# Post-norm sums taken by token: the reciprocals behind the output projection and the first down projection come back through a product

## The chip, the core and the metric

The kernel runs on one core of a Trainium2 chip. The metric is device time in microseconds. Matrix products run on TensorE (PE in the rows, its weight loads PEld), elementwise work on VectorE (DVE) and ScalarE (ACT), some squares are summed on GpSimd (POOL), and SyncE (SP) issues the weight transfers.

## The reference

Two transformer blocks run one after the other on 256 tokens of width D = 1024, the second with 16 meta tokens in front (272). What the change touches, cut from the reference:

```
def rms_norm(x, g):
    return x * lax.rsqrt(jnp.mean(x * x, axis=-1, keepdims=True) + EPS) * g
...
mix_x = concat([att_x, ml_x]) @ w_out
x = x + gt_m * rms_norm(mix_x, g_post_mix)                       # post-norm 1
fx = swiglu(modulate(rms_norm(x, g_pre_ffn), sh_f, sc_f), w_ffn_in, w_ffn_out)
x = x + gt_f * rms_norm(fx, g_post_ffn)                          # post-norm 3
...
h = h + 0.5 * swiglu(rms_norm(h, ffn1_norm), w_gate, w_up, w_down)     # gu1, dn1
... mixing ...
h = h + 0.5 * swiglu(rms_norm(h, ffn2_norm), w_gate, w_up, w_down)     # gu2, dn2
out = rms_norm(h, final_norm)
```

`modulate(h, shift, scale)` is h * (1 + scale) + shift. All tensors are float32.

## The kernel before, in words

Activations lie with features on the 128 partitions: 8 tiles k of 128 features by 256 (or 272) tokens. Every weight matrix streams through a ring of four slots, `raw[:, j]`. ScalarE copies a slot rounded into `hi[:, j]` and VectorE subtracts into `lo[:, j]` (`split` on both engines, lines 633 and 1203). TensorE makes each product as three (`split_mm`, lines 2121 to 2123): high weights by high activations, high weights by low activations, low weights by high activations. The phases in order are the input projections, `wout` (output projection), `gu0` and `dn0` (gate and up, and down projection of the first block), `gu1`, `dn1`, the projections and mixing of the second block, `wout2`, `gu2`, `dn2`. A gate-and-up phase has 11 iterations of four slots: slots 0 and 1 are the gate pair, 2 and 3 the up pair; a down phase has 4 iterations. `acc` and `wk` are the four accumulator banks each of PSUM. The order of each engine's work is written out by hand, with semaphores between engines.

**Post-norms 1 and 3** (`sum_squares` on TensorE, `norm_rms` on ScalarE, `post_norm` on VectorE). ScalarE squares the projection into `sq`, GpSimd adds up 6 or 7 of the 8 tiles, and TensorE sums over features with a matrix of ones as weights, so that the sum of each token stands on all 128 partitions, 256 columns wide (lines 2167 and 2171). ScalarE takes the root of 128x256 (`rms`, line 704), VectorE the reciprocal of 128x256 (`inv`, line 1261). Then VectorE goes tile by tile: `scaled` (Y times gain times inv, line 1662), `added` (to the residual R, line 1667), and, after ScalarE's rounded copy `n_high` (line 1017), `lower` (`n_low`, line 1707). TensorE starts the next gate-and-up phase with tile 0 as soon as its `n_low` is there, and follows tile by tile (`gate_up`, steps `PACED`). Meanwhile `keep_clock` (line 2607) issues products of 512 columns that nobody reads: 7 in post-norm 1, 16 in post-norm 3. In post-norm 1 TensorE also makes the late modulation columns (`ada_late`, line 2203; `ada_turn`, line 2211), which VectorE adds in between (`modulated_gain`, lines 1651 and 1654).

**The last norm** of the kernel already has the other form: `sq` as the weights and one column of ones as the moving operand (lines 2862 and 2866), so that the sums stand token by token on the partitions in two columns; root and reciprocal of 128x2 (lines 1186 and 2104); the identity scaled by each reciprocal into `xg` (line 2106); and one product of ones by `xg` (line 2870), which puts the reciprocals along the row on all partitions, in PSUM.

**The shift in gu0.** The first four iterations (`RAW_ITS`) run before the modulation is applied to all tokens. Two extra columns T and T+1 of `mH` and `mL` hold the shift, so their products are 258 wide; VectorE copies column T of the result to `bcol` (lines 1758 and 1764) and adds it.

**Evacuation in gu1 and gu2** (`gate_up_scaled`, VectorE): `sg` (gate pair times inv, line 1723, frees banks 0 and 1, ScalarE then applies silu), `hbuf` (up pair times sg, line 1731, frees banks 2 and 3), `g_low` (line 1734, after ScalarE's `g_high`). `pipeline` interleaves these with the splits of the next slots: iteration 0 is peeled, a loop follows, and the splits for the next phase come at the end as `behind` says.

## Time and profile before

| | us |
|---|---|
| median of 3 runs (lowest, highest) | 961.43 (961.24, 961.76) |
| profiled execution, its time | 963.83 |
| profiled execution, its span | 962.1 |
| PE busy | 947.8 (99%) |
| PEld busy | 879.4 (91%) |
| DVE busy | 635.6 (66%) |
| ACT busy | 495.6 (52%) |
| POOL busy | 68.3 (7%) |

The span is the first to the last instruction of the profiled execution; its time holds 1.7 us around that. Times in the rows are microseconds from the span's start. Matmuls are pipelined: a row's duration is longer than the distance to the next start, so the rate of TensorE is read from start to start. A matmul of float32 operands that are not rounded takes two passes and counts two in the rows (x8 for four products).

### The profile page before, as it was taken

Reading aid. Unit: us, or ns where it says so; the run is one execution under the profiler, and the core shown is the slowest. Engines: PE = TensorE matmul, PEld = TensorE weight load, DVE = VectorE, ACT = ScalarE, POOL = GpSimd, SP = SyncE. Lnnn points to the kernel's source line nnn. Section 1 sums busy time; section 2 is a strip of 40 time slices with the busy share of each in tenths; the row PEclk is TensorE's granted clock in tenths of the full one; section 3 lists DMA queues with packets and bytes.
Section 4 is the critical chain, followed back from the end, with each engine's and each line's share of the span. In section 5 each row is a group of like instructions: output and inputs, shape, how many; then the busy total and the mean of one; then the engine's idle time right before and its main releaser. Section 6 shows DMA issues by size and latency. Waiting matters only on the chain.

```text
span 962.1 us, 19333 instructions
## 1 busy us (share of the span) xinstructions
PE 947.8 (99%) x7543; PEld 879.4 (91%) x7543; DVE 635.6 (66%) x976; ACT 495.6 (52%) x760; POOL 68.3 (7%) x100
## 2 busy tenths in 40 slices
PE   8999999999999999999999999999999999999997
PEld 3776778899999999899999999999999999999996
DVE  4888887689655664765555646665778766665654
ACT  3765647656544543454444534645565654544540
POOL 0012002100000021000000000200120100000000
PEclk9999999999999999999999999999999999999998
DMA  9972437527766795266666744663445557667741
GB/s 361 400 262 89 132 132 237 162 85 217 265 190 191 219 289 148 77 197 175 175 176 191 216 120 132 212 191 110 120 144 160 170 175 220 195 187 225 211 120 44
DMA packets 189187, 176.12 MB, mean 183 GB/s; under 512 B 7312, under 2 KB 177824, under 8 KB 188752
## 3 DMA queue, kind: packets, MB, share of 16 engines
q1 hardware_dynamic: 183456, 154.29, 53.1%
q0 software_dynamic: 4960, 17.64, 5.2%
q10 hardware_dynamic: 720, 3.49, 0.9%
q8 instruction: 34, 0.56, 0.2%
q14 instruction: 17, 0.14, 0.1%
HBM read 174.32 MB, written 1.05 MB: 182 GB/s over the span
## 4 chain that ended last, share of the span: by engine, by line
PE 89%; DVE 7%; ACT 2%; issue 1%; POOL 0%; DVEq 0%; ACTq 0%; POOLq 0%
PE acc L2121 24%; PE acc L2122 23%; PE acc L2123 23%; PE acc L2514 2%; DVE lo L1203 1%; PE acc L2217 1%; PE acc L2319 1%; PE acc L2321 1%; PE acc L2320 1%; PE wk L2180 1%; PE wk L2121 1%; PE acc L2250 1%; PE wk L2123 1%; PE wk L2122 1%; PE wk L2250 1%
## 5 line engine op out<-in xcount | busy, mean ns | idle before, releaser
L1203 DVE TENSOR_TENSOR lo<-raw,hi 128x1024 fp32r<-128x1024 f32 (+1 forms) x259 | 331.8, 1288 | 208.1 <-ACT hi L633 207.8
L633 ACT ACTIVATE hi<-raw 128x1024 fp32r<-128x1024 f32 (+1 forms) x260 | 283.4, 1099 | 146.8 <-PE acc L2123 142.5
L2121 PE MATMUL acc<-n_high,hi 128*128 128x272 f32 (+3 forms) x792 | 227.5, 287 | 0.7 <-DVE hbuf L1731 0.4
L2122 PE MATMUL acc<-n_low,hi 128*128 128x272 f32 (+3 forms) x792 | 224.4, 283 | 0.0
L2123 PE MATMUL acc<-n_high,lo 128*128 128x272 f32 (+3 forms) x792 | 224.3, 283 | 0.0
L2121 PE MATMUL acc<-mixH,hi 128*128 128x256 f32 x624 | 174.4, 279 | 0.6 <-DVE gab L1960 0.5
L2122 PE MATMUL acc<-mixL,hi 128*128 128x256 f32 x624 | 173.5, 278 | 0.0
L2123 PE MATMUL acc<-mixH,lo 128*128 128x256 f32 x624 | 173.5, 278 | 0.0
L2121 PEld LDWEIGHTS acc<-n_high,hi 128*128 128x128 f32 (+1 forms) x792 | 148.8, 188 | 3.2 <-issue 1.4
L2121 PE MATMUL acc<-g_high,hi 128*128 128x256 f32 (+1 forms) x528 | 149.5, 283 | 0.0
L2123 PE MATMUL acc<-g_high,lo 128*128 128x256 f32 (+1 forms) x528 | 149.4, 283 | 0.0
L2122 PE MATMUL acc<-g_low,hi 128*128 128x256 f32 (+1 forms) x528 | 149.3, 283 | 0.0
L2122 PEld LDWEIGHTS acc<-n_low,hi 128*128 128x128 f32 (+1 forms) x792 | 148.6, 188 | 0.5
L2123 PEld LDWEIGHTS acc<-n_high,lo 128*128 128x128 f32 (+1 forms) x792 | 148.7, 188 | 0.2
L2121 PEld LDWEIGHTS acc<-mixH,hi 128*128 128x128 f32 x624 | 117.2, 188 | 1.5 <-DVE gab L1960 0.8
L2123 PEld LDWEIGHTS acc<-mixH,lo 128*128 128x128 f32 x624 | 118.2, 189 | 0.0
L2122 PEld LDWEIGHTS acc<-mixL,hi 128*128 128x128 f32 x624 | 117.2, 188 | 0.0
L2123 PEld LDWEIGHTS acc<-g_high,lo 128*128 128x128 f32 x528 | 100.7, 191 | 0.0
L2121 PEld LDWEIGHTS acc<-g_high,hi 128*128 128x128 f32 x528 | 99.3, 188 | 0.2 <-DVE lo L1203 0.2
L2122 PEld LDWEIGHTS acc<-g_low,hi 128*128 128x128 f32 x528 | 99.2, 188 | 0.0
L578 POOL TENSOR_TENSOR sq<-sq 128x256 f32<-128x256 f32 (+1 forms) x28 | 25.5, 909 | 476.1 <-ACT sq L935 424.7
L935 ACT ACTIVATE sq<-R (+3 forms) x36 | 15.9, 440 | 57.0 <-DVE R L1827 49.3
(436 smaller groups left out, 1244.6 us busy)
## 6 DMA issues: line engine op xcount, KB each, us to landing
raw<-in_w_in SPq DMA_DIRECT2D x52, 512.0 KB, 3.7
raw<-in_w_ffn_in SPq DMA_DIRECT2D x44, 512.0 KB, 4.5
raw<-in_ffn_w_gate SPq DMA_DIRECT2D x44, 512.0 KB, 3.9
raw<-in_ffn_w_up SPq DMA_DIRECT2D x44, 512.0 KB, 3.8
raw<-in_ffn_w_down SPq DMA_DIRECT2D x32, 704.0 KB, 4.6
stage<-in_w_late POOLq DMA_DIRECT2D x24, 512.0 KB, 5.0
raw<-in_w_ffn_out SPq DMA_DIRECT2D x16, 704.0 KB, 5.4
raw<-in_w_out SPq DMA_DIRECT2D x16, 512.0 KB, 3.9
```

The costliest lines, as they stand in the source:

```text
L578: ins = pool.tensor_tensor(sq[:, 0, 0:width], sq[:, 0, 0:width], sq[:, k, 0:width], ALU.add)
L633: act.activation(hi[:, j, 0:width], raw[:, j, 0:width], ACT.Copy).then_inc(hi_ready, 1)
L935: act.activation(sq[:, k, 0:width], R[:, k, t0:t0 + width], ACT.Square).then_inc(sq_ready, 1)
L1203: dve.tensor_tensor(lo[:, j, 0:width], raw[:, j, 0:width], hi[:, j, 0:width].bitcast(F32), ALU.subtract).then_inc(lo_ready, 1)
L2121: pe.matmul(out_, wH, xH, start=start, stop=False)
L2122: pe.matmul(out_, wH, xL, start=False, stop=False)
L2123: return pe.matmul(out_, wL, xH, start=False, stop=stop)
L2180: ins = pe.matmul(SLAB_BANK[n][32 * kk:32 * kk + 32, :], silu_c[:, 4 * q + kk, :], SLAB_MEM[n][2 * q + kk // 2][:, 512 * (kk % 2):512 * (k ...
L2217: pe.matmul(acc[:, 0, 0:width], cink[:, 0, 0, 0:P], cink.rearrange("p a b t -> p (a b t)")[:, 0:width], start=True, stop=True)
L2250: ins = pe.matmul(bank[:, T * m:T * m + T], ws[:, j, w], xs[:, k, 0:T], start=k == 0 and m == 0 and n == 0, stop=k == KD - 1 and n == 2, s ...
L2319: pe.matmul(out_, n5H[:, k, rows], hi[:, k // 2, w], start=k == 0, stop=False)
L2514: ins = pe.matmul(out_, ws[:, j, w], xs[:, k, :], start=k == 0 and m == 0 and n == 0, stop=k == KD - 1 and n == 2, skip_group_check=True)
```

## The change

- `sum_by_token` and `inv_along_row` take the place of `sum_squares` in post-norms 1 and 3. ScalarE's root and VectorE's reciprocal there work on 128x2, and VectorE scales the identity twice into `xg`. The reciprocals along the row stand in PSUM, bank 1 of `acc` (`POST_INV`), and `scaled` reads them from there.
- `keep_clock` issues 6 in place of 7 in post-norm 1, and 4 + 8 in place of 16 in post-norm 3. The wait for banks 0 and 1 (`set_free`) moves ahead of the row product.
- `mH` column T holds the rounded shift and `mH` column T+1 its remainder; `mL` has no extra columns, so the middle of the three products is 256 wide in the four first iterations of gu0. `bcol` becomes the sum of two columns.
- VectorE's order in gu1 and gu2: in iteration 0 `hbuf` goes ahead of the split of slot 2; in the loop `sg` goes ahead of the split of slot 1; at the end the split of slot 1 of the next phase goes ahead of `hbuf` and `g_low`.
- Semaphore counts follow (`sums_of`, `ginv_ready`).

The diff, cut to its core:

```diff
+        def sums_of(n):
+            return n + 2 + (n > 1) + (n > 3)
+        POST_INV = acc[:, 1, 0:T]
...
             def norm_rms(n, width):
-                act.wait_ge(ssq_ps, n + 2)
+                act.wait_ge(ssq_ps, sums_of(n))
+                if n in (1, 3):
+                    act.activation(rms[:, 0:2], wk[:, 0:2, 0], ACT.Sqrt, bias=EPS, scale=1.0 / D).then_inc(rms_ready, 1)
...
# VectorE, pipeline
                 if peel:
                     split(first + 1, 1, width)
                     evac(0, 1)
-                    split(first + 1, 2, width)
+                    if shifted:
+                        split(first + 1, 2, width)
+                    else:
+                        evac(0, 3, lambda: split(first + 1, 2, width))
...
                         for j in range(4):
                             split(first + i, j, width)
-                            evac(i - 1, j)
+                            evac(i - 1, {0: 1, 1: 0}.get(j, j) if peel else j)
...
             def post_norm(n, gain, lower, width):
-                norm_inv(n, T)
+                norm_inv(n, 2)
+                for h in range(2):
+                    ins = dve.tensor_scalar(xg[:, 0, P * h:P * h + P], ident, inv[:, h:h + 1], None, ALU.mult)
+                ins.then_inc(ginv_ready, 1)
+                dve.wait_ge(ssq_ps, sums_of(n) + 1)
                 def scaled(k):
                     dve.scalar_tensor_tensor(out=Y[:, k, :], in0=Y[:, k, :], scalar=gmod[:, k, gain:gain + 1],
-                                             in1=inv[:, 0:T], op0=ALU.mult, op1=ALU.mult).then_inc(y_scaled, 1)
+                                             in1=POST_INV, op0=ALU.mult, op1=ALU.mult).then_inc(y_scaled, 1)
...
# VectorE, gate_up_scaled
                                           ALU.mult).then_inc(acc_free[1], 1)
+                        if meanwhile:
+                            meanwhile()
                         dve.wait_ge(gh_ready, COUNT[name] * f + i + 1)
...
-                pipeline(name, 1024, evac, ahead, peel=True, behind=((0,), (), (), (1, 2, 3)))
+                pipeline(name, 1024, evac, ahead, peel=True, behind=((0,), (1,), (), (2, 3)))
...
-                    dve.tensor_copy(bcol[:, 0:2, :], src[:, :, T:T + 1])
+                    dve.tensor_reduce(bcol[:, 0:2, :], src[:, :, T:T + 2], mybir.AxisListType.X, ALU.add)
...
# TensorE
                 pe.matmul(out_, wH, xH, start=start, stop=False)
-                pe.matmul(out_, wH, xL, start=False, stop=False)
+                pe.matmul(out_[:, 0:xL.shape[-1]], wH, xL, start=False, stop=False)
...
+            def sum_by_token(n, beside=lambda: None):
+                pe.wait_ge(*SUM_READY[n - 1])
+                for h in range(2):
+                    pe.matmul(wk[:, h, 0:1], sq[:, 0, P * h:P * h + P], ones[:, 0:1], start=True, stop=False)
+                beside()
+                for k in range(SUMMED[n - 1], KD):
+                    pe.wait_ge(*squared(n, k))
+                    for h in range(2):
+                        ins = pe.matmul(wk[:, h, 0:1], sq[:, k, P * h:P * h + P], ones[:, 0:1], start=False, stop=k == KD - 1)
+                ins.then_inc(ssq_ps, 1)
+
+            def inv_along_row(n):
+                pe.wait_ge(ginv_ready, n // 2 + 1)
+                pe.matmul(POST_INV, ones, xg[:, 0, 0:T], start=True, stop=True).then_inc(ssq_ps, 1)
...
-            sum_squares(1, T, lambda: ada_late(2))
+            sum_by_token(1, lambda: ada_late(2))
             ada_late(3)
+            set_free(0, USE["gu0"])
+            inv_along_row(1)
             ada_turn(0)
             ada_turn(1)
-            set_free(0, USE["gu0"])
-            keep_clock("gu0", acc[:, 0, :], 7)
+            keep_clock("gu0", acc[:, 0, :], 6)
...
-            sum_squares(3, T)
-            keep_clock("gu1", acc[:, 3, :], 16)
+            sum_by_token(3)
+            set_free(0, USE["gu1"])
+            keep_clock("gu1", acc[:, 3, :], 4)
+            inv_along_row(3)
+            keep_clock("gu1", acc[:, 3, :], 8)
```

Two places where the order of instructions moves.

TensorE in post-norm 1, from the last product of `wout` to the first of `gu0`, before (`wk<-sq,cst` is the sum of squares, `cst` holds the ones, `late_b` the late modulation weights, `row` its rows being turned to columns):

```order
L2514 MATMUL acc<-mixH,lo 128x256
L2167 MATMUL wk<-sq,cst 128x256
L2203 MATMUL wk<-late_b,silu_c 32x512 x4
L2171 MATMUL wk<-sq,cst 128x256 x2
L2203 MATMUL wk<-late_b,silu_c 32x512 x4
L2211 MATMUL wk<-cst,row 128x1 x8
L2607 MATMUL acc<-hi 128x512 x7
L2121 MATMUL wk<-n_high,hi 128x258
```

and in the change:

```order
L2548 MATMUL acc<-mixH,lo 128x256
L2184 MATMUL wk<-cst,sq 128x1 x2
L2237 MATMUL wk<-late_b,silu_c 32x512 x4
L2189 MATMUL wk<-cst,sq 128x1 x4
L2237 MATMUL wk<-late_b,silu_c 32x512 x4
L2195 MATMUL acc<-xg,cst 128x256
L2245 MATMUL wk<-cst,row 128x1 x8
L2642 MATMUL acc<-hi 128x512 x6
L2138 MATMUL wk<-n_high,hi 128x258
```

The sums are two products of one column where one of 256 columns stood, and a product of 256 columns that waits for VectorE stands ahead of the turned rows and the clock products.

VectorE at the end of gu2 (the last gate pair, up pair and `g_low`) and the first splits for dn2 (slots of 1408), before:

```order
L1203 TENSOR_TENSOR lo<-raw,hi 128x1408
L1723 TENSOR_TENSOR sg<-acc,inv 128x2x256
L1731 TENSOR_TENSOR hbuf<-acc,sg 128x2x256
L1734 TENSOR_TENSOR g_low<-hbuf,g_high 128x512
L1203 TENSOR_TENSOR lo<-raw,hi 128x1408 x3
```

and in the change:

```order
L1212 TENSOR_TENSOR lo<-raw,hi 128x1408
L1738 TENSOR_TENSOR sg<-acc,inv 128x2x256
L1212 TENSOR_TENSOR lo<-raw,hi 128x1408
L1746 TENSOR_TENSOR hbuf<-acc,sg 128x2x256
L1751 TENSOR_TENSOR g_low<-hbuf,g_high 128x512
L1212 TENSOR_TENSOR lo<-raw,hi 128x1408 x2
```

The split of slot 1 moved from behind `g_low` to ahead of `hbuf`.

## Rows read from the trace of the kernel before

**Rows 1.** The page, part 1: busy us (share of the span) and instructions.
```profile
PE 947.8 (99%) x7543; PEld 879.4 (91%) x7543; DVE 635.6 (66%) x976; ACT 495.6 (52%) x760; POOL 68.3 (7%) x100
```
**Rows 2.** The waits of PE: engine line waited for: us in total, times, longest.
```profile
PE wk L2121 <- DVE n_low L1707: 1.7, 4, 0.8
```
**Rows 3.** Timeline, post-norm 1: start us, us, engine, line, operation, [idle before <-releaser].
```profile
192.88 1.75 DVE L1261 RECIPROCAL inv<-rms 128x256 f32<-128x256 f32 x1
...
193.35 1.95 PE L2211 MATMUL wk<-cst,row 128*128 128x1 f32 x16
195.16 1.86 PE L2607 MATMUL acc<-hi 128*128 128x512 f32 x7
197.35 0.36 PE L2121 MATMUL wk<-n_high,hi 128*128 128x258 f32 x1 [0.32 <-DVE n_low L1707]
```
**Rows 4.** Timeline, post-norm 3, between dn0 and gu1.
```profile
387.67 0.70 PE L2171 MATMUL wk<-sq,cst 128*128 128x256 f32 x2
...
388.88 1.75 DVE L1261 RECIPROCAL inv<-rms 128x256 f32<-128x256 f32 x1 [3.09 <-ACT rms L704]
390.67 0.48 DVE L1662 SCALAR_TENSOR_TENSOR Y<-Y,gmod,inv 128x256 f32<-128x256 f32 x1
...
392.85 0.37 PE L2121 MATMUL wk<-n_high,hi 128*128 128x272 f32 x1 [0.84 <-DVE n_low L1707]
```
**Rows 5.** Timeline, the last norm, which has the new form already.
```profile
953.62 0.61 PE L2866 MATMUL wk<-cst,sq 128*128 128x1 f32 x4
...
954.26 0.17 ACT L1186 ACTIVATE rms<-wk 128x2 f32<-128x2 f32 x1 [0.69 <-PE wk L2866]
954.47 0.17 DVE L2104 RECIPROCAL inv<-rms 128x2 f32<-128x2 f32 x1 [1.35 <-ACT rms L1186]
954.67 0.48 DVE L2106 TENSOR_SCALAR xg<-cst,inv 128x128 f32<-128x128 f32 x2
...
955.21 0.70 PE L2870 MATMUL wk<-xg,cst 128*128 128x256 f32 x2 [0.18 <-DVE xg L2106]
955.94 2.21 DVE L2111 TENSOR_TENSOR Y<-Y,wk 128x512 f32<-128x512 f32 x4 [0.79 <-PE wk L2870]
...
958.07 0.47 DVE L2113 SCALAR_TENSOR_TENSOR Y<-R,vec,wk 128x256 f32<-128x256 f32 x1
```
**Rows 6.** Stretches of PEld: us, busy (instructions), granted clock, DMA share, GB/s.
```profile
212.00:242.00 30.00, 30.00 (x250) 1.00 0.65 194
260.00:310.00 50.00, 50.00 (x426) 1.00 0.60 182
...
800.00:850.00 50.00, 50.00 (x442) 1.00 0.69 199
900.00:950.00 50.00, 50.00 (x426) 1.00 0.45 129
```
**Rows 7.** Timeline, gu1, end of the second gate pair and start of the up pair.
```profile
410.88 0.66 ACT L1004 ACTIVATE sg<-sg 128x544 f32<-128x544 f32 x1 [1.49 <-DVE sg L1723]
...
412.52 1.23 DVE L1203 TENSOR_TENSOR lo<-raw,hi 128x1024 fp32r<-128x1024 f32 x1 [1.67 <-ACT hi L633]
413.66 0.72 DVE L1731 TENSOR_TENSOR hbuf<-acc,sg 128x544 f32<-128x544 f32 x1
...
413.75 0.28 PE L2123 MATMUL acc<-n_high,lo 128*128 128x272 f32 x1
414.43 0.39 PE L2121 MATMUL acc<-n_high,hi 128*128 128x272 f32 x1 [0.40 <-DVE hbuf L1731]
```
**Rows 8.** Timeline, end of gu2 and start of dn2.
```profile
889.88 0.69 DVE L1731 TENSOR_TENSOR hbuf<-acc,sg 128x512 f32<-128x512 f32 x1 [3.60 <-PE acc L2123]
...
891.88 6.34 DVE L1203 TENSOR_TENSOR lo<-raw,hi 128x1408 fp32r<-128x1408 f32 x4
...
893.30 0.28 PE L2123 MATMUL acc<-g_high,lo 128*128 128x256 f32 x1
...
893.55 0.19 PEld L2121 LDWEIGHTS acc<-g_high,hi 128*128 128x128 f32 x1 [0.17 <-DVE lo L1203]
```

More of the change, by code:

```diff
@@ L701, in norm_rms @@
             def norm_rms(n, width):
-                act.wait_ge(ssq_ps, n + 2)
-                act.activation(rms[:, 0:width], wk[:, 0, 0:width], ACT.Sqrt, bias=EPS,
-                               scale=1.0 / D).then_inc(rms_ready, 1)
+                act.wait_ge(ssq_ps, sums_of(n))
+                if n in (1, 3):
+                    act.activation(rms[:, 0:2], wk[:, 0:2, 0], ACT.Sqrt, bias=EPS, scale=1.0 / D).then_inc(rms_ready, 1)
+                else:
+                    act.activation(rms[:, 0:width], wk[:, 0, 0:width], ACT.Sqrt, bias=EPS,
+                                   scale=1.0 / D).then_inc(rms_ready, 1)
             def slab_row(n):
@@ L1028, in _ @@
                     act.wait_ge(half_done, 8)
-                    act.activation(mH[:, :, T:T + 2], mods[:, 24:32, 0:1].broadcast_to([P, KD, 2]), ACT.Copy).then_inc(nh_ready, 1)
+                    act.activation(mH[:, :, T:T + 1], mods[:, 24:32, 0:1], ACT.Copy).then_inc(nh_ready, 1)
             norm_rms(1, T)
@@ L1184, in _ @@
             pipeline("dn2", SLOT, evac_dn(KD, T, 0), None, True)
-            act.wait_ge(ssq_ps, 9)
+            act.wait_ge(ssq_ps, sums_of(7))
             act.activation(rms[:, 0:2], wk[:, 0:4:3, 0], ACT.Sqrt, bias=EPS, scale=1.0 / D).then_inc(rms_ready, 1)
@@ L1212, in pipeline @@
                     evac(0, 1)
-                    split(first + 1, 2, width)
+                    if shifted:
+                        split(first + 1, 2, width)
+                    else:
+                        evac(0, 3, lambda: split(first + 1, 2, width))
                     if shifted:
@@ L1216, in pipeline @@
                     else:
-                        evac(0, 3)
                         split(first + 1, 3, width)
@@ L1719, in gate_up_scaled, with evac @@
             def gate_up_scaled(name, f, width, ahead):
-                def evac(i, j):
+                def evac(i, j, meanwhile=None):
                     if j == 1:
@@ L1763, in raw_inner @@
                     multiplied(name, i, 3)
-                    dve.tensor_copy(bcol[:, 2:4, :], acc[:, 2:4, T:T + 1])
+                    dve.tensor_reduce(bcol[:, 2:4, :], acc[:, 2:4, T:T + 2], mybir.AxisListType.X, ALU.add)
                     dve.wait_ge(lo_ready, 4 * (BASE[name] + i) + 5)
@@ L1834, in _ @@
                     dve.wait_ge(nh_ready, 17)
-                    dve.tensor_tensor(mL[:, :, T:T + 2], mods[:, 24:32, 0:1].broadcast_to([P, KD, 2]),
-                                      mH[:, :, T:T + 2].bitcast(F32), ALU.subtract).then_inc(nl_ready, 1)
+                    dve.tensor_tensor(mH[:, :, T + 1:T + 2], mods[:, 24:32, 0:1],
+                                      mH[:, :, T:T + 1].bitcast(F32), ALU.subtract).then_inc(nl_ready, 1)
             def modulated(k):
@@ L2107, in _ @@
             ins.then_inc(ginv_ready, 1)
-            dve.wait_ge(ssq_ps, 10)
+            dve.wait_ge(ssq_ps, sums_of(7) + 1)
             token_inv = wk[:, 1, 0:T]
@@ L2566, in gate_up @@
             def gate_up(name, t0, width, behind, first, steps, operands=(mH, mL), later=None):
-                xs = (lambda k: operands[0][:, k, t0:t0 + width], lambda k: operands[1][:, k, t0:t0 + width])
+                low = T if width == T + 2 else width
+                xs = (lambda k: operands[0][:, k, t0:t0 + width], lambda k: operands[1][:, k, t0:t0 + low])
                 g = BASE[name]
@@ L2747, in linear_roots @@
             def linear_roots():
-                pe.wait_ge(ginv_ready, 1)
+                pe.wait_ge(ginv_ready, 3)
                 for n in range(4):
@@ L2868, in _ @@
             keep_clock("dn2", acc[:, 1, :], 3)
-            pe.wait_ge(ginv_ready, 2)
+            pe.wait_ge(ginv_ready, 4)
             pe.matmul(wk[:, 1, 0:T], ones, xg[:, 0, 0:T], start=True, stop=True).then_inc(ssq_ps, 1)
```

## The prediction, made before the change was run

> **What bounds the kernel.** I read the shares first. PE and its weight loads are busy for 947.8 of 962.1 us, VectorE 66%, ScalarE 52% [rows 1]. So time can come only from two things: the places where TensorE stands still or makes products that nobody reads, and the rate at which its passes follow each other. The largest wait of PE inside the work that the change touches is the one for `n_low`: 1.7 us in four waits [rows 2]. The timeline then shows single places. In post-norm 1 TensorE turns rows and makes seven clock products until 197.03 and then waits 0.32 for VectorE [rows 3]. In post-norm 3 a chain runs from the sum at 387.67 over root and reciprocal to the first product at 392.85 [rows 4]. In gu1 the second up pair begins late by one `hbuf` [rows 7]. At dn2's second slot PE waits 0.17 for a `lo` [rows 8]. Last, the rate. A stretch of weight loads gives it as length over count: 30.00/250 = 0.1200 us per pass of 258 columns, 50.00/426 = 0.1174 per pass of 256 columns, and, also at 256 columns, 50.00/442 = 0.1131 [rows 6]. All four stretches have granted clock 1.00, the 2.4 GHz level, so the two rates at one width aren't the clock, and not the DMA share either: the wide spacing comes at a share of 0.60 and at 0.45, the close one at 0.69. I don't know what sets it. It matters below.
>
> **The time the sum starts from.** The profiled execution took 963.83, which is 2.40 above the median of 961.43. I take the differences from its rows and set their sum against both. A measurement of this kernel tells 0.2%, 1.9 us, from no change: under 959.5 is faster, over 963.4 slower.
>
> **Post-norm 1: -0.1.** On VectorE the reciprocal falls from 1.75 [rows 3] to 0.17 for 128x2, two `xg` of 0.48 together and the row product follow [rows 5]. From reciprocal to the first use of the product the last norm takes 955.94 - 954.47 = 1.47. That alone, with a root that is shorter too, would bring `n_low` some 0.5 forward. But the wait it removes is 0.32 [rows 3], and PE's queue gets longer: the row product costs 0.70, and one clock product less gives back 0.25 (seven take 1.86, [rows 3], a little over their spacing). The sums are even: where a product of 256 columns took two passes and 0.70 [rows 4], two products of one column take four passes and 0.61 [rows 5]. PE is at the turned rows at 193.35 [rows 3]; VectorE would have `xg` at about that time, so little waiting is added. Queue: 197.03 + 0.6 - 0.25 = 197.4 at worst, and 0.1 to 0.2 less as the row product overlaps the passes around it. I take 197.25 for 197.35. Bounds: -0.5, the VectorE chain decides, to +0.3, the row product waits and all behind it is late (turned rows, hence VectorE's late gains, hence `n_low`).
>
> **The narrower product in gu0: -0.3.** 8 tiles x 4 outputs x 4 iterations = 128 middle products go from 258 to 256 columns. By the rates 0.1200 and 0.1174 [rows 6] that is 128 x 0.0026 = 0.33; by columns alone 0.1200 x 2/258 x 128 = 0.12. VectorE's sum of two columns for a copy is eight small instructions beside a PE that is full: nothing. Uncovered it would be 1.4 at the very most, eight instructions at 0.17, the nearest small one [rows 5], and each takes the place of another such.
>
> **Post-norm 3: -0.7.** Here PE has no other work and the whole chain is on the path. Before, from the last sum to the first scaled tile: 390.67 - 387.67 = 3.00 [rows 4]. The new form with the same sizes, last sum to first use of the row: 955.94 - 953.62 = 2.32 [rows 5]. Difference 0.68. The first product of gu1 should come 4.5 us after the last sum's start instead of 5.18. Four clock products, 1.0 us, lie between sum and row product, where the chain needs 955.21 - 953.62 = 1.59: they end in time. Eight more, 2.0, lie behind it and end before `n_low`, some 2.2 later, as 392.85 - 390.67 shows. Bounds: -0.4, if the clock products hold the row product up by one of their lengths, to -0.9, if the tiles behind the first come earlier as well.
> `scaled` now reads its reciprocals from PSUM, eight times. The row with such an operand takes 0.47 [rows 5], the one from SBUF 0.48 [rows 4]: no cost.
> The Trainium skill (Perfetto Trace Analysis, Optimizing Scalar/DVE Operations) states for VectorE a data-access overhead per instruction of about 60 ns on SBUF and 125 ns on PSUM. By that figure the eight would take 8 x 0.065 = 0.5 longer, an estimate; this case's two rows disagree with it.
>
> **VectorE's order in gu1: -0.6.** PE started the second up pair at 414.43, where the pass before began at 413.75 [rows 7]: 0.68 for a spacing of about 0.12, so 0.56 lost. `hbuf` waited behind the `lo` of 412.52 to 413.66, though `sg` was ready at 411.54 [rows 7]. With `hbuf` first it ends near 412.3. The `lo` behind it ends near 413.75, just as PE comes to it: what is late next, and I count it as nothing; its bound is the 0.56 coming back. gu2 gains about 0.1 at most at its same place, left out. In the loops, `sg` ahead of the split of slot 1: the split then ends some 0.7 later but PE wants it only a pair later, so nothing.
>
> **Start of dn2: -0.25.** PE's second slot waits for the `lo` that ends about 893.50 [rows 8]: four in a row take 6.34, so 1.6 each, from 891.88. VectorE had stood idle for 3.60 before `hbuf` at 889.88 [rows 8]. In the change that split stands in this idle time and ends before `hbuf`. The step of 0.25 from 893.30 to 893.55 goes down to 0.113, and the refilling behind it, about 0.1, goes too. Of what is moved, `hbuf` could start late only if the split began within 1.6 of 889.88; 3.60 idle excludes that.
>
> **The rate in dn2: -2.1.** dn2 began at the close spacing of gu2 [rows 6] (the third row) and ran at the wide one behind this very gap, to its end (fourth row of the same group). It has 22 tiles x 8 outputs x 3 = 528 passes, 33 of them in the first slot, so 495 from 893.30 on: 495 x (0.1174 - 0.1131) = 2.1. I assume that the gap threw it over, and that without a gap it stays close. The only evidence is that the step stands exactly there. Bounds: 0, the spacing has another cause, and -2.1.
>
> **Sum.** -0.1 - 0.3 - 0.7 - 0.6 - 0.25 - 2.1 = -4.05: profiled 959.8, median **957.3** (961.43 - 4.05, rounded down with gu2's 0.1). Its own range is 956.3 to 958.3, from the bounds of the small terms.
>
> **Rivals.**
> *The rate is not won (0.25).* Wide spacing may belong to dn2 and not to the gap: for it speaks that 256-wide stretches elsewhere stay wide with no gap at all, as at 260 to 310 [rows 6]. Then -1.95, time 959.4; half of this case lies under 959.5.
> *The rate is won elsewhere too (0.07).* If the first narrower products or a smoother post-norm put the later part of gu0 and dn0 into the close spacing, the roughly 1200 passes there (from about 245 to 387 at 0.1174) x 0.0043 = 5.2 come on top: 952.1.
> *The rate is lost (0.05), the slower side.* The gu2 loop runs close [rows 6] from before 800. If the new order of VectorE's work, or a stall where `sg` now delays the split of slot 1, throws it over as dn2 was, some 1020 passes (from about 778 to 893 at 0.1131) x 0.0043 = 4.4 are paid and dn2's 2.1 isn't won: 961.43 - 1.95 + 4.4 = 963.9. It decides at one gap of PE of about 0.2 us in that loop; against it, the split has about 3 us of slack there, of which VectorE's idle 3.60 before `hbuf` [rows 8] is a sample.
> *PSUM operands cost (0.05).* VectorE's pace sets the first tiles in both post-norms. Instructions of one size with a PSUM operand do differ, 0.69 for `hbuf` [rows 8] and 2.21/4 = 0.55 for `Y` [rows 5], both 128x512. If half of those 0.14 fell on each of the eight in post-norm 3, they come late in a row, +0.5: 957.8. Against it speak 0.47 and 0.48 at the very size. The Trainium skill's rule named above would bring the same.
> *The change doesn't do what it says (0.03).* Post-norm 1's row product waits on its queue and post-norm 3's clock products hold up the other, both at their bounds with no rate won: -0.1 + 0.4 + 0.3 + 2.1 = 2.7 less gain, 960.1.
>
> **How the numbers follow.** Forecast 0.55, rivals 0.25, 0.07, 0.05, 0.05, 0.03. Under 959.5: 0.55 + half of 0.25 + 0.07 + 0.05 = 0.80; over 963.4: 0.05; the rest 0.15. The range leaves out 952.1 and 963.9 and reaches a little over 959.4 and 960.1 above, and below the forecast's own 956.3 by the further bounds of post-norm 1 and 3: 955.6 to 960.3.
>
> **What would show it.** Right: the first gu1 product 4.5 after the last sum of dn0; no row of idle time at gu1's second up pair; no `lo` before PE at dn2's second slot; x442 in a 50 us stretch of weight loads in dn2; x251 or x252 for 30 us in gu0's first iterations. Wrong: x426 still in dn2 without a gap (the rate's cause is another), fewer than x442 in the gu2 loop (the slower side), or `Y` rows of over 0.52 in post-norm 3 (PSUM costs).

## The result, and the profile after

The changed kernel took 953.26 us, the median of 13 runs (952.24 to 956.05); the kernel before 961.43 (954.76 to 969.89, 13 runs). The ratio is 0.9926 with a 95% interval of 0.9903 to 0.995. In two later sets on other chips it was 0.9954 (0.9927 to 0.9981) and 0.9954 (0.9932 to 0.9975). It is faster, by 0.5 to 0.7%, more than the forecast's 0.43%, and outside its range. In this set the kernel before scatters over 15 us and the changed one over 4 (over 6.7 in the second set); that scatter turns out to be the heart of the matter.

The page of the changed kernel, part 1, with the span:

```profile
span 950.7 us, 19356 instructions
...
PE 936.4 (98%) x7552; PEld 870.2 (92%) x7552; DVE 633.2 (67%) x980; ACT 496.8 (52%) x760; POOL 68.9 (7%) x100
```

The profiled execution took 952.44 for 963.83. To see where the 11.4 us went I cut both traces at the same instructions, at the first pass of a phase each time (a pass is one product of TensorE; gu2 is counted from the pass behind its sum of squares):

| from first pass to first pass, us | before | after | difference | forecast |
|---|---|---|---|---|
| up to the last pass of wout | 189.66 | 188.51 | -1.15 | 0 |
| post-norm 1 (last pass of wout to first of gu0) | 7.69 | 7.54 | -0.15 | -0.1 |
| gu0, first four iterations | 48.35 | 47.40 | -0.95 | -0.3 |
| gu0 later and dn0 (to its last pass) | 141.22 | 135.90 | **-5.32** | 0 |
| post-norm 3 (last pass of dn0 to first of gu1) | 5.95 | 5.32 | -0.63 | -0.7 |
| gu1 | 134.17 | 133.57 | -0.60 | -0.6 |
| gu2 | 111.83 | 111.72 | -0.11 | -0.1 |
| dn2 (to its last pass) | 62.16 | 59.73 | **-2.43** | -2.35 |

The first row is not the change's. Of its 1.15, 0.57 lie between the first pass of `wout` and its last, where TensorE's granted clock differs; the same stretch of PE before, and in the changed kernel:

```profile
153.00:159.00 6.00, 6.00 (x32) 0.72 0.74 244
153.00:159.00 6.00, 5.67 (x43) 1.00 0.81 277
```

Over all 18 profiles of this document twelve have 0.69 to 0.72 in this stretch, and the last pass of `wout` then comes at 189.1 to 191.3; six have 1.00, and it comes at 188.1 to 188.7. Both kinds of kernel are in both groups (e2, with the old post-norms, has 1.00; e13, the changed kernel again, has 0.72), so this is another thing that differs between executions of one program. The other 0.58 arose earlier; the first twelve products of the program already took 8.15 before and 7.02 after.

Post-norm 3, timeline of the changed kernel, which answers to [rows 4]:

```profile
380.10 0.61 PE L2189 MATMUL wk<-cst,sq 128*128 128x1 f32 x4
380.56 1.18 PE L2642 MATMUL acc<-hi 128*128 128x512 f32 x4
380.74 0.17 ACT L711 ACTIVATE rms<-wk 128x2 f32<-128x2 f32 x1 [0.42 <-PE wk L2189]
381.01 0.17 DVE L1272 RECIPROCAL inv<-rms 128x2 f32<-128x2 f32 x1 [2.64 <-ACT rms L711]
381.75 0.70 PE L2195 MATMUL acc<-xg,cst 128*128 128x256 f32 x2
...
382.49 0.48 DVE L1677 SCALAR_TENSOR_TENSOR Y<-Y,gmod,acc 128x256 f32<-128x256 f32 x1 [0.79 <-PE acc L2195]
...
384.67 0.36 PE L2138 MATMUL wk<-n_high,hi 128*128 128x272 f32 x1 [0.38 <-DVE n_low L1722]
```

The first product of gu1 comes 384.67 - 380.10 = 4.57 behind the start of the last sums, where it was 5.18. `scaled` reads its reciprocals from PSUM in 0.48, as it did from SBUF.

gu1's second gate pair and up pair, VectorE and TensorE, which answers to [rows 7]:

```profile
403.42 0.72 DVE L1746 TENSOR_TENSOR hbuf<-acc,sg 128x544 f32<-128x544 f32 x1 [0.78 <-PE acc L2140]
404.31 1.23 DVE L1212 TENSOR_TENSOR lo<-raw,hi 128x1024 fp32r<-128x1024 f32 x1 [0.17 <-ACT hi L639]
405.54 0.28 PE L2140 MATMUL acc<-n_high,lo 128*128 128x272 f32 x1
405.69 0.36 PE L2138 MATMUL acc<-n_high,hi 128*128 128x272 f32 x1
```

`hbuf` is first, and of the wait of 0.56 only 405.69 - 405.54 - 0.12 = 0.03 is left: the `lo` behind it ends at 405.54, just as PE comes. The pass after it comes 0.20 later and not 0.12, so a hitch of 0.1 in all remains.

End of gu2 and start of dn2, VectorE, which answers to [rows 8]; the split of slot 1 lies ahead of `hbuf`:

```profile
879.38 1.63 DVE L1212 TENSOR_TENSOR lo<-raw,hi 128x1408 fp32r<-128x1408 f32 x1 [1.97 <-ACT hi L639]
881.01 0.69 DVE L1746 TENSOR_TENSOR hbuf<-acc,sg 128x512 f32<-128x512 f32 x1
```

The rate, stretches of PEld as in [rows 6]: gu0's first iterations, gu0 later, gu1, gu2, dn2.

```profile
212.00:242.00 30.00, 30.00 (x254) 1.00 0.70 209
260.00:310.00 50.00, 50.00 (x443) 1.00 0.66 197
...
420.00:470.00 50.00, 50.00 (x407) 1.00 0.63 181
...
800.00:850.00 50.00, 50.00 (x443) 1.00 0.67 190
885.00:935.00 50.00, 50.00 (x443) 1.00 0.50 145
```

dn2 is close, as forecast (443 for 426), and so is gu0 later, 443 where [rows 6] has 426. That second step is the 5.32 of the table. gu0's first iterations have 254 where the forecast named 251 or 252.

### The profile page after: what moved, and what is told of

It reads as the page before. It is cut to its first block, busy times and chain, and to the rows that moved or that the text cites. A ratio compares the mean times of both kernels' runs of the same rounds, so it can differ in the third digit from the quotient of the medians.

```text
span 950.7 us, 19356 instructions
## 1 busy us (share of the span) xinstructions
PE 936.4 (98%) x7552; PEld 870.2 (92%) x7552; DVE 633.2 (67%) x980; ACT 496.8 (52%) x760; POOL 68.9 (7%) x100
## 4 chain that ended last, share of the span: by engine, by line
PE 86%; DVE 8%; ACT 3%; issue 1%; DMA 1%; SPq 1%; DVEq 0%; ACTq 0%
PE acc L2138 24%; PE acc L2139 23%; PE acc L2140 23%; DVE lo L1212 2%; PE acc L2548 1%; DMA slab_hi<-in_w_ada 1%; PE acc L2353 1%; ACT hi L639 1%; PE acc L2355 1%; PE acc L2354 1%; PE acc L2284 1%; PE wk L2138 1%; PE wk L2139 1%; PE wk L2140 1%; PE wk L2284 1%
## 5 line engine op out<-in xcount | busy, mean ns | idle before, releaser
L2139 PE MATMUL acc<-n_low,hi 128*128 128x272 f32 (+2 forms) x792 | 224.2, 283 | 0.0
```

The costliest lines, as they stand in the source:

```text
L2139: pe.matmul(out_[:, 0:xL.shape[-1]], wH, xL, start=False, stop=False)
```

## The experiments

I call a stretch close at 113.3 ns a pass and wide at 117.8 (256 columns); at 272 columns the two levels turned out to be 123.3 and 126.7. These are means over a stretch, from the starts of its passes.

### The same kernels again, and the narrower product alone

e1 is the kernel before, e4 the changed kernel, both unaltered. e2 has of the diff only this, with the columns of mH and mL that belong to it:

```diff
-                pe.matmul(out_, wH, xL, start=False, stop=False)
+                pe.matmul(out_[:, 0:xL.shape[-1]], wH, xL, start=False, stop=False)
...
-                    dve.tensor_copy(bcol[:, 0:2, :], src[:, :, T:T + 1])
+                    dve.tensor_reduce(bcol[:, 0:2, :], src[:, :, T:T + 2], mybir.AxisListType.X, ALU.add)
```

and e3 is the changed kernel with just this taken back.

> The kernel before once more, unchanged. Theory A (the spacing of a long stretch of 256-wide passes follows from the program: the same program gives the same spacing): gu0 later and dn0 wide again, 426 weight loads in 50 us, dn2 wide again behind a gap of about 0.25 at its second slot, device time within 1 us of 961.4. Theory B (the spacing is drawn anew in each execution, by the moment at which a stretch starts): one or more of these stretches has 442 in 50 us here, and the time is lower by 5.2 for gu0 and dn0 and by 2.1 for dn2.

> The kernel before with the narrower middle product of gu0 alone (256 columns in place of 258, the remainder of the shift beside it in mH). Theory N (the 258, 256, 258 mixture is what lets the 256-wide passes behind it fall into the close spacing): gu0 later and dn0 at 442 in 50 us, about 5.8 us faster than before, dn2 unchanged. Theory P (the post-norms' new timing did it): gu0 later and dn0 stay at 426, 0.3 to 0.6 us faster. Theory B (drawn in each execution): either, and the timed rounds scatter by about 5 us.

> The changed kernel with the narrower product taken back (258 columns in all three products, shift in mH and mL as before). Theory N: gu0 later and dn0 wide, 426 in 50 us, about 5.8 us slower than the changed kernel, so 4 to 5 under the kernel before less dn2's 2.4: some 3.5 to 4 us faster than before. Theory P: they stay at 442, 0.3 to 0.6 slower than the changed kernel. Theory B: scatter of about 5 us among its rounds.

> The changed kernel once more. Theory A: 442 weight loads in 50 us in gu0 later, dn0, gu2 and dn2, time near 953. Theory B: at least one of these stretches at 426 in some execution, times scattering by 2 to 5 us.

| | gu0, first four | gu0 later, dn0 | post-norm 3 | gu1 | dn2 | time, us (runs) |
|---|---|---|---|---|---|---|
| before | 48.35 | 141.22 | 5.95 | 134.17 | 62.16 | |
| e1, before again | 48.33 | **135.90** | 5.95 | 134.16 | **59.98** | 956.95 (1) |
| e2, narrower product | 47.63 | 135.90 | 5.95 | 134.17 | 59.99 | 956.37 (12) |
| e3, without it | 48.12 | 141.22 | 5.33 | 133.59 | 59.73 | 958.56 (12) |
| after | 47.40 | 135.90 | 5.32 | 133.57 | 59.73 | 953.26 (13) |
| e4, after again | 47.40 | 135.90 | 5.32 | **136.71** | 59.73 | 954.51 (10) |

Stretches of PEld in e1, gu0 later, dn0, gu2 and dn2:

```profile
260.00:310.00 50.00, 50.00 (x443) 1.00 0.64 193
330.00:370.00 40.00, 40.00 (x354) 1.00 0.83 258
800.00:850.00 50.00, 50.00 (x443) 1.00 0.67 192
890.00:940.00 50.00, 50.00 (x443) 1.00 0.54 159
```

The very program that was wide in gu0 later and in dn2 is close in both here, at the same granted clock. Theory A has fallen, and with it my reading of [rows 8]: e1 has the same gap at dn2's second slot and stays close behind it (the wait of 0.17 in the second line):

```profile
888.62 0.28 PE L2123 MATMUL acc<-g_high,lo 128*128 128x256 f32 x1
888.87 0.19 PEld L2121 LDWEIGHTS acc<-g_high,hi 128*128 128x128 f32 x1 [0.17 <-DVE lo L1203]
```

What differs is small: from the first pass behind the gap to the next it is 226 ns in the kernel before, which then runs wide, and 222, 224 and 223 in e1, e2 and e6, which stay close. With one wide case that is a hint and not a rule.

e4 shows the same in the other direction, in a place nobody had looked at. Its gu1 and dn1 ran wide, here in two stretches of PEld, where the changed kernel's first profile has 407:

```profile
420.00:470.00 50.00, 50.00 (x396) 1.00 0.61 177
530.00:580.00 50.00, 50.00 (x397) 1.00 0.53 151
```

The short phases, on the other hand, agree between executions of one form to 0.1 us or better (e14, below, is the one exception). So each part's own worth can be read without the scatter: the narrower product 48.34 - 47.63 and 48.12 - 47.40, 0.7 both ways, twice the forecast's 0.3.

The whole times say how much hangs on it. Without the narrower product the changed kernel's ratio to the kernel before is 1.0005 (0.9976 to 1.0033) in e3 and 1.0003 (0.9972 to 1.0035) in e14, so nothing is measurable; with the narrower product alone, e2, it is 0.9976 (0.9955 to 0.9998).

### Shifting the phase

If a level is locked by the moment at which a stretch starts, a product of another width must be able to move it. e5, in the changed kernel:

```diff
+                    w = SCAN[name][j]
+                    pe.matmul(acc[:, 1, 0:w], hi[:, j, 0:P], hi[:, j, 0:w], start=True, stop=True)
                     for kk in range(HALF):
```

> The changed kernel with one more product, which nobody reads, at the head of every slot of dn0, dn1 and dn2: 258, 262, 266, 270 columns in the four slots of dn0, 276, 284, 292, 300 in dn1, 274, 280, 290, 300 in dn2, each four times. Theory G (the spacing is locked by the few nanoseconds at which a stretch starts, and one product of another width moves it): the 33 passes behind a product of a given width have the same spacing in all four iterations, and some widths give the close and others the wide one, at 256 columns 113.3 and 117.8 ns. Theory H (the level is a condition of the whole execution or of the phase of the program, such as memory traffic, and not of the start): all slots of a phase alike, whatever the width. Under H the time is that of the changed kernel plus 48 products at about 0.12, 5.8 us.

The unread products in dn2, from the timeline of TensorE; 33 passes lie between two of them:

```profile
893.99 0.29 PE L2652 MATMUL acc<-hi 128*128 128x290 f32 x1
897.87 0.30 PE L2652 MATMUL acc<-hi 128*128 128x300 f32 x1
901.89 0.29 PE L2652 MATMUL acc<-hi 128*128 128x274 f32 x1
905.78 0.29 PE L2652 MATMUL acc<-hi 128*128 128x280 f32 x1
```

Behind 290 a slot takes 897.87 - 893.99 = 3.88, behind 300 it takes 4.02, behind 274 again 3.89. The 33 passes behind 300 were wide in all four iterations, 117.8 ns, and the product of 274 brought them back to 113.3 the three times that it came behind them. All of dn0 (258 to 270 columns) and of dn1 (276 to 300) was at the lower level. Theory G stands: one product of other length can switch the level, and the same length in the same place does the same each time. Theory H (memory traffic, a condition of the execution) falls.

### One part of VectorE's order at a time

e6 puts `behind` back as it was, e8 the peeled iteration, and e7 is the kernel before with the new order alone. e8, and e15 below, is

```diff
-                    if shifted:
-                        split(first + 1, 2, width)
-                    else:
-                        evac(0, 3, lambda: split(first + 1, 2, width))
+                    split(first + 1, 2, width)
...
+                        evac(0, 3)
                         split(first + 1, 3, width)
```

and e6

```diff
-                pipeline(name, 1024, evac, ahead, peel=True, behind=((0,), (1,), (), (2, 3)))
+                pipeline(name, 1024, evac, ahead, peel=True, behind=((0,), (), (), (1, 2, 3)))
```

> The changed kernel with the split of slot 1 of dn2 put back behind hbuf and g_low. By the rows: a gap of 0.22 to 0.25 at dn2's second slot, dn2's first to last pass 59.98 where the spacing is close (59.73 without the gap), 62.16 where it is wide. Theory G: gu2 itself stays close, and behind the gap either may come; wide if the distance over the gap is 0.226, close if it is 0.222 or 0.224. The theory of the forecast (the gap always throws it over): wide.

> The kernel before with VectorE's new order in gu1 and gu2 alone. From first pass to first pass: gu1 133.6 for 134.17, gu2 111.72 for 111.83, dn2 59.73 for 59.98 or 62.16, the two post-norms and the raw part of gu0 as before (7.69, 5.95, 48.34). gu0 later and dn0 with the 258-wide product ahead of them: by theory N either level may come (one close, two wide so far); 135.9 or 141.2.

> The changed kernel with the peeled iteration of gu1 and gu2 as before (hbuf behind the split of slot 2). gu1 134.1, half a microsecond more than 133.57. Theory G adds: the stall of 0.5 behind the second gate pair gives gu1 a new start at 272 columns, so that it comes to 123.3 ns even where it began at 126.7, as in the last run of the changed kernel, which stayed at 126.7 through gu1 and dn1 and lost 5 us.

e6: dn2 59.98, the gap is back, and what follows it is close; the theory of the forecast is refuted again (e1, e2 and now e6). It had 953.34 (10 runs). e7: gu1 133.62, gu2 111.73, dn2 59.73, post-norms 7.69 and 5.94, as expected; gu0 later was close this time. Its ten runs lie between 954.0 and 967.3, ratio 1.0001 (0.9967 to 1.0034): beside this scatter a gain of 0.9 can't be seen. e8 had 954.55 (10 runs), ratio 0.994 (0.9913 to 0.9968): gu1 134.16, and it began wide (126.7 ns in its first 58 passes) and was close (123.3) behind the stall, through to the end of dn1.

That is a possible price of the stall's removal. In 18 profiles gu1's first unbroken stretch began wide in 8, and the start alone tells it: the first two passes stand 327 or 328 ns apart in those eight, 329 to 333 in the ten others. Where the old order's stall of 0.5 followed (e2, e8), the rest was close. In the new order it stayed wide in all four that had nothing else in the way (e4, e9, e10, e14): 3.1 us in gu1 and 1.7 in dn1.

### Does the narrower product set the level behind it?

> The changed kernel with dn0 and dn2 unrolled. Each has eight trials: an unread product of 258, 264, 270, 276, 282, 288, 294 or 300 columns, then one slot of 33 passes in a mixture, then a slot of 256-wide passes alone, whose spacing is read. The mixture is 258, 258, 258 columns in dn0 (as gu0's first iterations were before) and 258, 256, 258 in dn2 (as they are in the change). Theory N (the narrower middle product makes what follows close): behind 258, 256, 258 all eight read 113.3 ns, behind 258, 258, 258 some read 117.8. The theory that the mixture has no hand in it: both read alike, all close, or wide in as many of the one as of the other.

> The same with the mixtures exchanged (258, 256, 258 in dn0 and 258, 258, 258 in dn2) and other shifts: 256, 260, 266, 272, 278, 284, 292, 298 columns. Theory N: all eight of dn0 at 113.3 ns, some of dn2 at 117.8. If the phase of the program decides and not the mixture, dn2's eight are close as well, or the wide ones stand in the same phase as in the run before.

```diff
...
+                        pe.matmul(acc[:, 1, 0:w], hi[:, j, 0:P], hi[:, j, 0:w], start=True, stop=True)
+                    nH, nL = MIXED[name] if j % 2 == 0 else (T, T)
```

The order of the trials in e9's dn2 is visible in four stretches of PEld of equal length: the 256-wide slot behind the shift of 276, the mixture and the 256-wide slot of 282, and the next mixture:

```profile
919.20:922.70 3.50, 3.50 (x33) 1.00 0.70 206
923.10:926.60 3.50, 3.50 (x31) 1.00 0.68 200
927.10:930.60 3.50, 3.50 (x31) 1.00 0.74 211
931.20:934.70 3.50, 3.50 (x31) 1.00 0.00 0
```

The third is the wide one, 31 where the first has 33. In so short a stretch the count is coarse (the mixtures have 31 as well); from the starts of its passes the third runs at 117.8 ns. Behind 258, 258, 258 all sixteen stretches were close; behind 258, 256, 258 fourteen, and two wide (both where the mixture itself ran at about 122 ns, its slowest). That is the opposite of theory N. As a mechanism "the mixture makes it close" is refuted in dn0 and dn2. The mixtures have levels of their own there, by the product ahead of them: 258, 258, 258 ran at 119.8 to 122.0 ns, and 258, 256, 258 at 117.7 to 122.1.

e11 and e12 have gu0's wide product again (an unlike start for gu0 later), and shift gu1, whose loop is written out for it:

```diff
+                            arrived(g + i, 2 * s)
+                            pe.matmul(wk[:, 3, 0:n], hi[:, 2 * s, 0:P], hi[:, 2 * s, 0:n], start=True, stop=True)
+                            pair(g + i, USE[name] + i, s, *xs, width)
```

> The changed kernel with 258-wide middle products in gu0 as before, and with an unread product of 256, 264, 272 ... 392 columns at the head of each of the 18 pairs of gu1 from the third iteration on. Two questions. First, gu0 later and dn0: without the narrower product two of four executions were wide there, with it none of eight; if that is no chance, this has even odds of 141.2 for 135.9. Second, gu1 at 272 columns: theory G says that some widths of the unread product bring a stretch from 126.7 to 123.3 ns or back, by the width and the level before; theory H says that gu1 keeps one level throughout.

> The same with other widths in falling order, 396, 388 ... 260. First, again even odds of a wide gu0 later and dn0 if the narrower product matters there, 135.9 if both are alike and close. Second, by theory G the widths that brought gu1 from 126.7 to 123.3 in the run before, or left it there, lie next to those that do so here.

In e11 gu1 began wide, 126.7, and the first product, of 256 columns, made it 123.3. Of the other seventeen one threw it wide again, the one of 368, and the next, of 376, brought it back. Products and the starts between them in e11:

```profile
497.82 0.33 PE L2633 MATMUL wk<-hi 128*128 128x368 f32 x1
504.06 0.33 PE L2633 MATMUL wk<-hi 128*128 128x376 f32 x1
510.16 0.34 PE L2633 MATMUL wk<-hi 128*128 128x384 f32 x1
```

6.24 behind 368, 6.10 behind 376. In e12 gu1 began at 123.3 and none of the eighteen (396 down to 260, 364 and 372 among them) moved it. gu0 later and dn0 took 135.90 in e11 and 141.22 in e12, even odds as expected without the narrower product.

The kernels with shifts ran once each and are read for their stretches alone; their times were 960.75 (e5), 966.31 (e9), 964.10 (e10), 956.86 (e11) and 962.18 (e12).

### Four kernels on one chip

> The changed kernel, timed beside the three others of this set on one chip. gu0 later and dn0 135.9 (close), gu1 133.6 or 136.7 (begun at 123.3 or at 126.7; in the latter case dn1 is wide too, and the two lose 5.0 together). By the profiles so far the second comes in three of eight executions of kernels with the new order in gu1: times in two groups, near 952.5 to 954 and 957 to 959.

> The changed kernel with 258-wide middle products in gu0, as once before. If the narrower product keeps gu0 later and dn0 close (wide in none of eight profiles with it, in three of six without): 0.7 slower by its own cost plus 5.3 in half of the executions, a median or mean about 3.4 above the changed kernel's and a far wider scatter. If it has no hand in it: 0.7 above, with the same scatter.

> The changed kernel with the peeled iteration's order as before, so with the stall of 0.5 in gu1. gu1 134.2 always; no times in the group near 957 to 959 that a wide gu1 and dn1 give. Mean about 0.6 - 3/8 x 5.0 = 1.3 below the changed kernel's if the stall is what ends a wide start, 0.6 above it if not.

> The changed kernel with one unread product of 256 columns ahead of gu1's third iteration, the one that brought gu1 from 126.7 to 123.3 in the run with shifts. By theory G: gu1 133.7 to 134.1, never 136.7, dn1 at 123.3, no times in the upper group, 0.12 slower than the best of the changed kernel and about 1.7 faster in the mean. If the product has no such effect, or throws a close gu1 wide: the same two groups as the changed kernel, or the upper one more often.

e14 is e3 again and e15 is e8 again. e16 is the changed kernel with

```diff
+                if name == "gu1":
+                    arrived(g + 2, 0)
+                    pe.matmul(wk[:, 3, 0:256], hi[:, 0, 0:P], hi[:, 0, 0:256], start=True, stop=True)
                 with pe.Fori(RAW_ITS + 1 if later else 2, COUNT[name]) as i:
```

| | runs | median | mean | lowest, highest | gu0 later, dn0 | gu1 |
|---|---|---|---|---|---|---|
| before | 31 | 960.42 | 958.85 | 954.71, 963.64 | | |
| e13, changed | 12 | 954.60 | 954.56 | 952.62, 957.08 | 135.89 | 133.58 |
| e14, wide product | 12 | 959.42 | 960.44 | 954.46, 966.38 | 141.22 | 136.72 |
| e15, old gu1 order | 12 | 953.90 | 954.38 | 952.84, 956.27 | 135.90 | 134.15 |
| e16, one more product | 9 | 953.08 | 953.31 | 952.43, 955.22 | 135.89 | 133.96 |

**The narrower product.** The mean of e14 is 5.9 above e13's (95% interval 3.0 to 8.7), of which 0.7 is the product's own. Its runs stand in groups (954.5 to 956.0 three, 959.1 to 959.8 five, 964.1 to 966.4 four), as one or two of the 5 us levels give them. Its profile, of 966.3 us, has both, gu0 later and gu1 as stretches of PEld:

```profile
260.00:310.00 50.00, 50.00 (x426) 1.00 0.63 190
420.00:470.00 50.00, 50.00 (x397) 1.00 0.65 190
```

Over all profiles gu0 later and dn0 were wide in four of seven with the wide product (before, e3, e12, e14; not e1, e7, e11) and in none of eleven with the narrower one. So it is shown, by profiles and by times, that the narrower product in gu0 makes the close level there far likelier; how is open, since e9 and e10 did not reproduce it by the mixture alone. Whether it always does isn't known: e2, which has it, ran in 954.15 and in 961.33 at the same mean granted clock of 0.998, and no profile shows where those 7.2 went.

**gu1's stall.** e15 and e13 are alike (954.38 and 954.56, a difference of -0.2 with an interval from -1.2 to 0.9). That fits 0.58 gained in gu1 and given back in the executions that stay wide, but times as near as this don't show it. My odds of three in eight were too high: only one of e13's twelve runs, 957.08, lies in that group, and of all 35 timed runs of the changed kernel four lie there (three of them in e4).

**A second draw.** What is left of the scatter is mostly the granted clock. In e15 the fastest run, 952.84, had a mean of 0.998 over its span, and the slowest, 956.27, had 0.994. In e8, e15 and e16, where no run stands apart, time and clock go together with a correlation of -0.93 to -0.97, at 0.63 to 0.74 us for each 0.001 of clock. The spacings are a draw beside this one: 957.08 in e13 came at 0.998, as did 953.11, and the mean clock of e13 and of e14 is the same, 0.996.

**One more product.** In its profile gu1 began wide, and the product ended that. Timeline of TensorE in e16:

```profile
411.32 0.29 PE L2139 MATMUL acc<-n_low,hi 128*128 128x272 f32 x1
411.44 0.29 PE L2140 MATMUL acc<-n_high,lo 128*128 128x272 f32 x1
411.57 0.28 PE L2631 MATMUL wk<-hi 128*128 128x256 f32 x1
411.69 0.29 PE L2138 MATMUL acc<-n_high,hi 128*128 128x272 f32 x1
```

gu1 took 133.96 with a tenth of it wide, and dn1 ran at 123.3. Mean and median are 1.3 and 1.5 under the changed kernel's and its highest run is 955.22 for 957.08; with 12 and 9 runs the means differ by 1.25, with a 95% interval from 0.2 to 2.3. Its ratio to the kernel before is 0.9943 (0.9919 to 0.9968). But its nine runs had the better clock, 0.9974 on the mean for 0.9962, and by the 0.63 to 0.74 us for each 0.001 that alone is some 0.8 of the 1.25 (an estimate from these runs). Held to the same clock, and without e13's 957.08, the two differ by 0.2 with an interval of 0.5 either way. So the product does what it is for in the one profile; that it makes the kernel faster is not shown. It is the changed kernel plus one product that nobody reads.

## Why the prediction was wrong

Point by point, against the table of phases:

- **Post-norm 1** (-0.1): -0.15. Right, with a wait of 0.27 of the row product for `xg` that I had put at little.
- **The narrower product** (-0.3): -0.7 (e2, e3), so mis-sized. I priced 128 passes by their own width. All 384 passes of the mixture came closer, 120.8 ns on the mean before and 118.9 after (e2 and after alike); whether the narrower pass lets its neighbours in sooner, or the mixture fell on another of its levels, isn't shown. Another -0.2 of the table's -0.95 stands in e3 without it; it lies in the first 24 passes, comes with the new post-norm 1 and was left out.
- **Post-norm 3** (-0.7): -0.63, by the chain that the last norm's rows had shown. Right. The rival of dearer PSUM operands is refuted, 0.48 for 0.48. The Trainium skill (Perfetto Trace Analysis, Optimizing Scalar/DVE Operations) states twice the overhead on PSUM; in this instruction's duration no trace here shows it.
- **gu1** (-0.6): -0.6, and the `lo` that I named as next late is what is left. But "I count it as nothing" missed that a stall can also end a wide start (e2, e8).
- **Start of dn2** (-0.25): 59.98 to 59.73 (e6, e7). Right.
- **The rate in dn2** (-2.1): -2.18 in the profile, and yet wrong as a cause. "I assume that the gap threw it over" is the step that failed: with the same gap e1, e2 and e6 stayed close. It was this execution's draw, and that the table has -2.43 for a forecast of -2.35 is luck.
- **The rate won elsewhere** had a chance of 0.07 and was what happened, 5.3 us. This is the term that put the time outside the range: the sum has nothing for gu0 later and dn0, the profile -5.32. The rival named the narrower product as a possible cause, and the runs bear that out in part: wide in none of eleven profiles with it. But the close level doesn't need it; without it three of seven profiles, e1 of the unaltered kernel among them, were close.
- **The last rival's sum** has a slip: the steps of 0.4, 0.3 and 2.1 make 2.8 and not 2.7. Its time of 960.1 fits 2.8, and no chance hangs on it.

The sum of what the program itself changed is 0.15 + 0.7 + 0.2 + 0.63 + 0.6 + 0.1 + 0.25 = 2.6 us. The rest of the median's difference of 8.2 is what differs between executions: levels, some bound to the change (gu0 later and dn0, by the narrower product) and some not (dn2), and the clock. The fault behind both is one: I had one profile of a kernel with two levels in it, saw them side by side in [rows 6], wrote that I didn't know what sets them, and still priced one of them as if it were a property of the code. My range of 4.7 us was narrower than that one unknown, 5.2 in one place and 2.1 in another. The three runs of before (961.24 to 961.76) hid it, since they had fallen together; thirteen lie between 954.76 and 969.89.

## What to carry to other kernels

Where TensorE streams without a break, read its rate stretch by stretch and in more than one execution before you price a change of the rate; two rates at one width and one clock can be a draw and not a property of the phase. Compare edits by phases cut at the same instructions, which agree to 0.1 us or better while whole times scatter by ten; and before you read a difference of 1 us between whole times, look at the mean granted clock of the runs. A stall at the start of a long stretch gives it a second start and can end a wide one (two of two here), and so can one short product that nobody reads, for 0.12 us (two of two at 256 columns in a 272-wide stream). Neither is shown to pay: a product of another width, 368 or 300, threw a close stream wide.

## What the runs showed of the hardware

- At granted clock 1.00 a stream of weight load and matmul has two steady spacings: 113.3 and 117.8 ns at 256 columns, 123.3 and 126.7 at 272. Either one lasts for as long as nothing breaks the stream, up to 1511 passes, across loops, slots and phases.
- Which one comes is decided at the start of the stream and differs between executions of one program. A single pass of another width can switch it: in e5's 256-wide stream 300 columns threw it wide four times of four and 274 brought it back three times of three; in e11's 272-wide one 368 threw it wide and 256 and 376 brought it back, and in e12 eighteen widths from 260 to 396 did nothing to a close stream. No run here gives a rule for the widths.
- The granted clock differs between executions: 0.69 to 0.72 from 153 to 159 in twelve of 18 profiles and 1.00 in six. Its mean over a run lies between 0.994 and 0.999, and the time goes with it: e8 took 952.93 at 0.999 and 956.58 at 0.994.
- In e14 it also fell in post-norm 1: stretches of PEld there, with granted clock 1.00 until 196 and then 0.52 and 0.63.

```profile
194.00:196.00 2.00, 1.97 (x18) 1.00 0.78 248
196.00:198.00 2.00, 1.50 (x7) 0.52 0.04 14
198.00:200.00 2.00, 1.90 (x11) 0.63 0.00 0
```

  It had run late modulation columns, one-column sums and the row product, with short idle times, before. That is the 1.2 GHz level for most of the stretch; post-norm 1 took 8.59 for 7.53, and gu0's first iterations 48.61 for 48.12. No other of the 18 profiles shows it there, so whether the new form makes it more likely can't be said.
- In gu0's first iterations passes that alternate 258, 256, 258 columns run at 118.9 ns on the mean where three of 258 run at 120.8; in e9 and e10, behind other starts, the same mixtures ran anywhere from 117.7 to 122.1 and from 119.8 to 122.0. What inside TensorE makes the two levels, no run here tells.
